# Last feed-forward: up and down in three passes over split values, 128 positions a core

### What is the reference?

```python
for layer in range(2):
    h = rms_norm(x, mix_norm_g[layer])
    x = x + mixer(h)          # layer 0: conv + attention, layer 1: gated spatial MLP
    h = rms_norm(x, ffn_norm_g[layer])
    x = x + conv_ffn(h, ...)

def conv_ffn(h, w_gate, w_up, dw_w, dw_b, w_down):      # 1024 -> 2816 -> 1024
    g = causal_dwconv(h @ w_gate, dw_w, dw_b)           # 3 taps over positions
    return (jax.nn.silu(g) * (h @ w_up)) @ w_down
```

### Which lines change?

In the last feed-forward alone, h and the up and down weights are split into a high and a low part and multiplied in three fp32r passes. The tokens stand in TensorE and up to 512 weight columns move, so the up product comes out by token: ScalarE scales it, TensorE turns it back by 128x128 transposes, and the hidden block is split too and stands for the down product. Each 128x1024 weight tile costs one ScalarE copy and one VectorE subtraction, into four slots; one up and one down tile are dealt to each block, and down lags by three blocks. The gate stays plain with 130 columns. The residual x is put into the accumulators by identity matmuls; the output is stored by token. A core now owns the positions 2 to 129 of its 130 (the last core's last two are the first two of the sequence), which adds small instructions for those columns: `last_convs` ahead of the first key weight splits, a four-column product in every gate block of both feed-forwards, and a second SiLU instruction. For weights the stream order of the last part is changed to fit.

```diff
+GROUPS, LAG = (FB + 3) // 4, 3
+UPS = range(1, FB - 3)
...
+def up_tile(b):
+    return 1 + (b - 1) // 4, (b - 1) % 4
...
+LAST, USED = [("g", 0), ("u", 0, 0), ("u", 0, 1)], [("u", 0, t) for t in range(4)]
+for b in range(1, FB + LAG):
+    if b in UPS:
+        j, t = up_tile(b)
+        if t % 2 == 0:
+            LAST.append(("u", j, t // 2))
+        USED.append(("u", j, t))
+    if b < FB and b % 2 == 0:
+        LAST.append(("g", b // 2))
+    if b >= LAG:
+        if (b - LAG) % 2 == 0:
+            LAST.append(("d", (b - LAG) // 2))
+        USED.append(("d", b - LAG))
+LAST_PAIR = {what: P_FFN1 + i for i, what in enumerate(LAST)}
+NPAIRS = P_FFN1 + len(LAST)
+USE = {what: i for i, what in enumerate(USED)}
+SPLIT_PAIR = [(LAST_PAIR[(*what[:-1], what[-1] // 2)], what[-1] % 2) for what in USED]
...
+LAST_SLOTS = 4
+HIGH_AT = {b: (LAST_SLOTS + 2 * b, LAST_SLOTS + 2 * b + 1) for b in range(FB - 3)}
+HIGH_AT.update({FB - 3: (len(USED) - 2,), FB - 2: (len(USED) - 1,)})
+LOW_AT = {b: (LAST_SLOTS + 2 * b - 1, LAST_SLOTS + 2 * b) for b in range(1, FB - 2)}
+LOW_AT.update({0: (LAST_SLOTS,), FB - 2: (len(USED) - 1,)})
...
@@ -807,7 +881,88 @@
                         mm = pe.matmul(bank(GO_BANKS[m % 4], 0, OUT), weights(pair, i, k), u[:, b, :], start=b == 0, stop=b == GB - 1)
...
                     mm.then_inc(w_used, 1)
-            ffn(1)
+            def last_gate(b):
+                pair = LAST_PAIR["g", b // 2]
+                landed(pair)
+                if b >= 2:
+                    pe.wait_ge(g_ext, FB + b - 1)
+                else:
+                    pe.wait_ge(x_add, 2 * KB + 3)
+                plain(pair, b % 2, bank(b % 2, 0, OUT), hn, 2, MIX,
...
+            def residual():
+                for m in range(KB):
+                    pe.matmul(bank(5 + m // 4, m % 4 * P, (m % 4 + 1) * P), x[:, m, 4:MIX], ident[:], start=m % 4 == 0, stop=False)
+            def token_roots():
+                pe.wait_ge(st_exp, 5)
+                pe.matmul(bank(7, 0, 1), rstdN[:, 4:MIX], ident[:, 0:1], start=True, stop=True).then_inc(rt_done, 1)
+            def split_ready(i):
+                pe.wait_ge(f_lo, i + 1)
+                return wh1[i % LAST_SLOTS], wl1[i % LAST_SLOTS]
+            def last_up(j, t):
+                if t == 0:
+                    if j == 0:
+                        pe.wait_ge(ul_done, 1)
+                    elif j >= 2:
+                        pe.wait_ge(ut_done, j - 1)
+                n = P * group_size(j)
+                per = 1024 // n
+                w = split_ready(USE["u", j, t])
+                for kk in range(per):
+                    k, ks = per * t + kk, slice(kk * n, (kk + 1) * n)
+                    mm = passes(bank(up_bank(j), 0, n), (uh[:, k, :], ul[:, k, :]), (w[0][:, ks], w[1][:, ks]), k == 0, k == KB - 1)
+                mm.then_inc(f_used, 1)
+            def last_turn(j):
+                pe.wait_ge(ut_done, j + 1)
+                if j == 1:
+                    pe.wait_ge(rt_in, 1)
+                elif j >= 2:
+                    pe.wait_ge(f_hid, 4 * (j - 1))
+                for i in range(group_size(j)):
+                    mm = pe.transpose(bank(turned_bank(j), i * P, (i + 1) * P), ut[:, j % 2, i * P:(i + 1) * P], ident[:])
+                mm.then_inc(ut_turn, 1)
+            def last_down(b, half, w):
+                ks = slice(half * HALF, (half + 1) * HALF)
+                return passes(bank(5 + half), (hidh[:, b % 4, :], hidl[:, b % 4, :]), (w[0][:, ks], w[1][:, ks]), False, b == FB - 1)
+            for b in range(FB):
+                if b in UPS:
+                    last_up(*up_tile(b))
+                last_gate(b)
+                if b == 0:
+                    norm_stats(3)
+                    residual()
+                    for t in range(4):
+                        last_up(0, t)
+                    token_roots()
+                elif b == 1:
+                    last_turn(0)
+                elif b % 4 == 0:
+                    last_turn(b // 4)
+                if b >= LAG:
+                    w = split_ready(USE["d", b - LAG])
+                    pe.wait_ge(f_hidl, b - LAG + 1)
+                    for half in range(2):
+                        mm = last_down(b - LAG, half, w)
+                    mm.then_inc(f_used, 1)
+            for half in range(2):
+                for b in range(FB - LAG, FB):
+                    w = split_ready(USE["d", b])
+                    pe.wait_ge(f_hidl, b + 1)
+                    mm = last_down(b, half, w)
+                    if half:
+                        mm.then_inc(f_used, 1)
+                    elif b == FB - 1:
+                        mm.then_inc(f_down, 1)
...
-                b0 = FB * f
-                norm_root(2 * f + 1)
-                act.preload_act_table_set(SILU)
-                for b in range(FB):
-                    dw = C_DW + 4 * (b0 + b)
-                    act.wait_ge(g_out, b0 + b + 1)
-                    act.activation(tC[:, b % 2, :], tG[:, b % 2, 2:MIX], ACT.Identity, scale=col(dw + 2), bias=col(dw + 3)).then_inc(g_tap2, 1)
-                    act.wait_ge(g_tap0, b0 + b + 1)
-                    act.activation(tC[:, b % 2, :], tC[:, b % 2, :], ACT.Silu).then_inc(g_silu, 1)
-
-            ffn(0)
+            def gate_tap(b, n):
+                dw = C_DW + 4 * b
+                act.wait_ge(g_ext, b + 1)
+                act.activation(tC[:, b % 2, 0:n + 2], tG[:, b % 2, 2:n + 4], ACT.Identity, scale=col(dw + 2), bias=col(dw + 3)).then_inc(g_tap2, 1)
...
+                if i >= LAST_SLOTS:
+                    act.wait_ge(f_used, i - LAST_SLOTS + 1)
+                else:
+                    act.wait_ge(y_f, GB)
+                act.activation(wh1[i % LAST_SLOTS][:], ring[SLOT[pair]][:, half * 1024:(half + 1) * 1024], ACT.Copy).then_inc(f_hi, 1)
+            def up_out_last(j):
+                n = P * group_size(j)
+                if j == 0:
+                    act.wait_ge(rt_done, 1)
+                    act.activation(rtok[:], bank(7, 0, 1), ACT.Copy).then_inc(rt_in, 1)
+                    act.wait_ge(rt_in, 1)
+                if j >= 2:
+                    act.wait_ge(ut_turn, j - 1)
+                act.wait_ge(f_used, USE["u", j, group_size(j) - 1] + 1)
+                act.activation(ut[:, j % 2, 0:n], bank(up_bank(j), 0, n), ACT.Copy, scale=rtok[:, 0:1]).then_inc(ut_done, 1)
+            def hidden_high(b):
+                act.wait_ge(f_hid, b + 1)
+                if b >= 4:
+                    act.wait_ge(f_used, USE["d", b - 4] + 1)
+                act.activation(hidh[:, b % 4, :], hidf[:, b % 2, :], ACT.Copy).then_inc(f_hidh, 1)
             for m in range(KB):
                 norm_square(3, m, KB + 3 + m + 1)
-            ffn(1)
+                if 1 <= m <= LAST_SLOTS:
+                    last_split(m - 1)
+            act.wait_ge(hn_done, 3 * KB)
+            act.activation(uh[:], hn[:, :, 4:MIX], ACT.Copy).then_inc(uh_done, 1)
+            norm_root(3)
+            act.preload_act_table_set(SILU)
+            for b in range(FB):
+                if b == 1:
+                    up_out_last(0)
+                elif b and b % 4 == 0:
+                    up_out_last(b // 4)
+                gate_tap(FB + b, P)
+                for i in HIGH_AT.get(b, ())[0:1]:
+                    last_split(i)
+                gate_silu(FB + b, P)
+                for i in HIGH_AT.get(b, ())[1:2]:
+                    last_split(i)
+                if b == 1:
+                    hidden_high(0)
+                if b:
+                    hidden_high(b)
+            act.wait_ge(f_used, len(USED))
+            act.activation(result[:, HALF:D], bank(6), ACT.Copy).then_inc(res_done2, 1)
...
+            def last_convs():
+                w = par[:, C_CONVW:C_CONVW + CB * TAPS].rearrange("p (m k) -> p m k", k=TAPS)
+                dve.wait_ge(live_in, 16)
+                dve.tensor_tensor(cmask[:], a[:, :, OUT:GLU], liveB[:, MIX:].unsqueeze(1).broadcast_to([P, CB, TAPS + 1]), ALU.mult).then_inc(cx_step, 1)
+                for j in range(2):
+                    dve.wait_ge(cx_step, 2 * j + 1)
+                    dve.tensor_tensor(cprod[:], cmask[:, :, j:j + TAPS], w, ALU.mult).then_inc(cx_step, 1)
+                    dve.wait_ge(cx_step, 2 * j + 2)
+                    dve.tensor_reduce(cex[:, :, j], cprod[:], mybir.AxisListType.X, ALU.add).then_inc(cx_step, 1)
+                dve.wait_ge(cx_step, 5)
+                for j in range(2):
+                    dve.tensor_tensor(cex[:, :, j], cex[:, :, j], par[:, C_CONVB:C_CONVB + CB], ALU.add).then_inc(cx_step, 1)
             def query_out(p):
...
             taps(8)
             glu_out(3)
             gated(3)
...
+            dve.wait_ge(cv_tap, DVE_TAPS)
+            dve.wait_ge(cx_step, 7)
+            dve.tensor_copy(acc[:, :, OUT:MIX], cex[:]).then_inc(cx_step, 1)
...
-            def ffn(f):
-                t0 = (T_FFN0, T_FFN1)[f]
-                b0 = FB * f
```

(183 more changed lines are left out.)

73 lines of the change are left out of this document (39 added, 34 removed).

### What did one profiled run look like?

One profiled execution on the slowest core, in us unless ns is written; L12 is line 12 of the kernel. 1 busy time (PEld: TensorE's weight loads), 2 busy tenths in 40 slices (PEclk: granted clock), 3 DMA queues, 4 the chain that ended last, 5 costly groups with the idle time before them and its releaser, 6 DMA issues.

```text
span 493.7 us, 9105 instructions; the slowest of 8 cores (489.3 to 493.7 us)
## 1 busy us (share of the span) xinstructions
PE 470.9 (95%) x3842; PEld 452.6 (92%) x3842; DVE 194.2 (39%) x581; ACT 133.8 (27%) x279; POOL 34.2 (7%) x79
## 2 busy tenths in 40 slices
PE   4989999999998999999999999999999999999992
PEld 3989996767998999999999999999999999999991
DVE  3459866877123323223324223552113322332331
ACT  4358535543523111111113312212112111111110
POOL 4000000000017600000000200000110000000000
PEclk9999999999999999999999999999999999999997
DMA  8999323312499999999999999999996999900004
GB/s 228 333 336 310 125 85 97 96 29 85 130 306 334 327 333 334 327 339 331 332 340 332 336 338 340 333 334 333 303 313 191 285 293 301 287 15 1 1 0 43
DMA packets 19112, 117.69 MB, mean 238 GB/s; under 512 B 2176, under 2 KB 3456, under 8 KB 5888
## 3 DMA queue, kind: packets, MB, share of 16 engines
q1 hardware_dynamic: 18352, 115.48, 73.4%
q10 hardware_dynamic: 720, 1.64, 1.2%
HBM read 116.58 MB, written 0.53 MB: 237 GB/s over the span
## 4 chain that ended last, share of the span: by engine, by line
PE 86%; DVE 4%; DMA 4%; ACT 3%; issue 1%; DVEq 0%; SPq 0%
PE ps L457 44%; PE ps L715 16%; PE ps L462 11%; PE ps L807 6%; DMA ring<-wstream 4%; PE ps L677 3%; DVE acc L1077 1%; PE ps L550 1%; PE ps L662 1%; PE ps L573 1%; PE ps L772 1%; PE ps L584 1%; ACT L1004 1%; DVE wl L1038 0%; DVE hn L1203 0%
## 5 line engine op out<-in xcount | busy, mean ns | idle before, releaser
L457 PE MATMUL ps<-hn,ring 128*128 128x130 f32 (+1 forms) x1920 | 226.4, 276 | 1.5 <-issue 0.9
L457 PEld LDWEIGHTS ps<-hn,ring 128*128 128x128 f32 x1920 | 220.4, 191 | 2.4 <-issue 1.2
L715 PE MATMUL ps<-hid,ring 128*128 128x130 f32 x704 | 85.6, 275 | 1.5 <-DVE hid L1236 1.5
L715 PEld LDWEIGHTS ps<-hid,ring 128*128 128x128 f32 x704 | 81.9, 191 | 1.8 <-issue 1.8
L1008 ACT ACTIVATE tC<-tG,par 128x130 f32<-128x130 f32 x44 | 21.8, 495 | 148.6 <-DVE tG L1225 148.6
L1225 DVE TENSOR_TENSOR tG<-ps,rstdN 128x132 f32<-128x132 f32 (+1 forms) x44 | 13.0, 295 | 120.5 <-PE ps L457 115.8
L1077 DVE SCALAR_TENSOR_TENSOR acc<-a,par,acc 128x132 f32<-128x132 f32 x120 | 33.7, 350 | 0.3 <-ACT acc L849 0.3
L807 PE MATMUL ps<-u,ring 128*128 128x130 f32 x256 | 28.8, 275 | 0.0
L807 PEld LDWEIGHTS ps<-u,ring 128*128 128x128 f32 x256 | 28.7, 190 | 0.0
L457 PE MATMUL ps<-hf,ring 128*128 128x162 f32 (+1 forms) x128 | 20.5, 325 | 7.3 <-DMA ring<-wstream 7.3
L457 PEld LDWEIGHTS ps<-hf,ring 128*128 128x128 f32 x128 | 19.8, 214 | 7.5 <-DMA ring<-wstream 7.5
(11 more groups left out here) (174 smaller groups left out, 424.8 us busy)
## 6 DMA issues: line engine op xcount, KB each, us to landing
ring<-wstream SPq DMA_DIRECT2D x101, 1024.0 KB, 21.6
xr<-xo SPq DMA_DIRECT2D x4, 608.0 KB, 16.1
bm<-bias ACTq DMA_DIRECT2D x5, 320.0 KB, 3.2
ring<-wstream SPq DMA_DIRECT2D x2, 512.0 KB, 7.8
ringk<-wstream SPq DMA_DIRECT2D x1, 1024.0 KB, 17.1
ringv<-wstream SPq DMA_DIRECT2D x1, 1024.0 KB, 20.7
bm<-bias SPq DMA_DIRECT2D x3, 320.0 KB, 20.1
wspr<-wsp SPq DMA_DIRECT2D x1, 512.0 KB, 4.3
```

Of the source, the lines that this page charges most:

```text
L457: mm = pe.matmul(out, weights(n, half, k), src[:, k, c0:c1], start=k == 0, stop=k == KB - 1)
L715: mm = pe.matmul(down_bank(m), weights(pair, b % 2, m), hid[:, b % 2, :], start=b == 0 and m % 3 == 0, stop=last)
```

### What were the times without the change?

| | |
|---|---|
| measured, median of 3 | 494.2 us (494.18 to 494.38) |
| the profiled execution | 495.41 us; span of its slowest core 493.7 us, all cores 489.3 to 493.7 |
| TensorE busy | 470.9 us, 95% |
| VectorE busy | 194.2 us, 39% |
| ScalarE busy | 133.8 us, 27% |
| read from memory | 116.58 MB, 237 GB/s over the span |
| plain products with hn (L457), half records | 1920, mean 276 ns |
| down products (L715), half records | 704, mean 275 ns |
| ScalarE first tap (L1008), SiLU (L1010) | 44 each, mean 495 and 312 ns |
| chain that ended last | PE 86%, DVE 4%, DMA 4%, ACT 3% |

### What happened to the run time?

New time over old: 0.9839, so faster.

The kernel after takes 486.23 us (486.06 to 486.54) against 494.19 us in the same session: 0.9839 of before, 95% interval 0.9822 to 0.9856, so 8.0 us less. The slowest core's span falls from 493.7 to 484.8 us, but the eight cores, once 489.3 to 493.7, now end between 479.4 and 484.8.

A forecast was written before the change was run, and what follows sets the result against it. The prediction took TensorE to bound the last feed-forward, with VectorE and ScalarE deciding how much of the 12 us saving arrives. It summed -6 + 1.8 - 0.5, some 4.5 us less, to 489.5 us, range 483 to 497.

The forecast's parts named there:

- the feed-forward giving 6 us: Last feed-forward: TensorE's sum falls by 12 us, of which about 6 reach the kernel time.
- the store half a microsecond: End of the kernel: storing the output by token gives back about 0.5 us.
- early small work taking 1.8: Outside the last feed-forward: `last_convs` adds about 1.5 us, longer small steps at the first feed-forward's end 0.3 us.
- The step on the VectorE loop: Steady blocks, last feed-forward: VectorE's loop, laid end to end with waits, is about 4.65 us, a tie with TensorE's 4.6.
- wait for gate banks from block 1 on: Last feed-forward, blocks 1 and 2: VectorE full, TensorE short at 3.1 us; it waits, a lag of about 4 us never recovered.
- TensorE's own work: Last feed-forward: 116 us of matmuls become 104 us with triples, residual matmuls and transposes, 12 less.
- the 1 to 2 forecast: End of the last feed-forward: another 1 to 2 us pass before the last hidden block.
- new VectorE work ahead of the key weights: Ahead of the key splits: `last_convs` puts about 1.8 us on VectorE, costing the kernel about 1.5 us.
- the small steps after it: First feed-forward: its longer small steps hide behind TensorE, save 0.3 us at its end.

### Why the time fell by 8 us, and which steps of the forecast held

The forecast was 489.5 us (483 to 497), with the feed-forward giving 6 us, the store half a microsecond, and early small work taking 1.8. Measured: 486.2. The direction and the size of the largest term held; the store and the early part did not come as it had them.

**The main cause is the last feed-forward.** The forecast: 128 positions in three fp32r passes of 512 columns cost 0.69 us where four plain matmuls cost 0.88, which, less what is added, saves TensorE 12 us, of which half arrives. From the end of the output projection to the last down product the traces show 119.7 us before and 112.8 to 114.5 after. Two kernels that differ by it and its small additions alone (the old one with its result stored in long rows, ratio to before 0.9926; the new one with the mask inside the parameters, 0.9808; each beside the old kernel in its own session) lie 0.9881 apart, 5.9 us, give or take 1.3. This term was right in size.

**The step on the VectorE loop was wrong.** It laid VectorE's durations and ScalarE's queue end to end, found 4.65 us against TensorE's 4.6, and let TensorE wait for gate banks from block 1 on, about 4 us that are not recovered. No wait for a gate bank is in the trace. Most VectorE instructions start before the one ahead has ended (a 1.22 us subtraction is followed 1.14 us later, a 0.29 us product 0.21 us later), so the loop takes 4.15 us and VectorE waits 0.4 to 1.0 us for TensorE in most blocks. One more addition of 0.42 us in each of 16 blocks cost the kernel 1.5 us (0.3 to 2.7), not 6; VectorE's wait for TensorE in the middle 45 us fell from 4.9 to 1.3 us and TensorE stayed fully busy.

**The lost half of the gain lies at the two ends.** TensorE's own work was forecast to fall from 116 to 104 us. It fell from 118.6 (119.7 less 1.1 of waits) to 106.5, by a kernel that makes hardly any low parts and needs 108.8 us with 2.3 of waits. Both sums were some 2.5 us short, and the saving of 12 came whole: 12.1. Before, the shortfall is mainly that a plain matmul takes 0.224 us over the whole stage where the forecast had 0.22; after, it was not taken apart. What ate half of the saving are waits: on core 5 1.1 us for the low part of the weights that block 2 uses first, 0.8 in block 4 for ScalarE's copy of a group to be transposed, 2.0 in block 20 for ScalarE's copy of the last group and 1.3 for the last hidden block (1.3 to 1.9 over the cores, within the 1 to 2 forecast), and 0.4 of issue; and a half clock, 1.2 GHz, for some 4 us, worth some 1.7. Making that copy one block earlier moved the waits rather than removed them: 484.7 us, ratio 0.9830 against 0.9839, the last hidden block waiting 2.1 us and the half clock behind it. Cutting VectorE's subtractions for the low parts to 8 of 1024 columns took most of them together, 3.8 us (ratio 0.9761). So the end is set by VectorE's and ScalarE's queue, but the steady blocks by TensorE. That the forecast also had half of the saving lost is therefore partly luck: it laid some 4 us to a wait in the steady blocks that does not exist.

By the Trainium skill's page "TensorE: Matmul & The Clock Gate", section "What's actually happening", the array's clock is gated to 1.2 GHz after idleness and has only two levels. The traces agree on the level: passes 0.43 us apart after a wait of about 2 us against 0.23. They show it behind some such waits and not behind others: core 2 went through waits of 2.0 and 1.9 us with every pass behind them at full clock.

**The store was mis-sized, 0.5 us forecast.** The old kernel wrote 1024 rows of 520 bytes per core, the last store landing 8.7 us after its issue on the slowest core; the new one writes 256 rows of 2 KB, landing in 2.0 us. Storing the old kernel's result in 384 rows of 1560 and 1040 bytes, and nothing else, brought 3.6 us (ratio 0.9926, 0.9911 to 0.9941). The forecast took its 0.5 us from no row of the stores.

The Trainium skill's page "DMA: Bandwidth & Descriptors", section "Specifications", asks for at least 512 bytes in a transfer for line rate. By that, the old rows would be just long enough; the traces here do not agree for eight cores that store at once, since rows two to three times as long took the last landing on the slowest core from 8.7 to 3.2 us.

**The early loss was given to the wrong thing.** The forecast charged 1.5 us to new VectorE work ahead of the key weights. In the new kernel with its mask inside the parameters, the key passes start at 35.9 to 36.2 us, as in the old kernel with long rows (35.5 to 36.3), so that work costs nothing there, and the small steps after it cost 0.4 us up to the end of the output projection, where 0.3 was forecast. The loss is the mask's own broadcast transfer, which the change puts ahead of the third pair of weights and for which the forecast had no term. On four of the eight cores the DMA rate then falls for some 5 us (47 to 118 GB/s between 14 and 16 us, against 292 or more on the others), everything later starts 2 to 4 us late, and the slowest core sets the time. With the mask carried in the rows of the parameters, the same bytes and no transfer of its own, the eight cores end within 0.8 us of each other (481.0 to 481.8 instead of 479.4 to 484.8) and the kernel takes 1.5 us less than with it (0.9808 against 0.9839; the intervals leave 0.2 to 2.9, and the slowest core's span fell by 2.3 to 3.0). Five of the eight kernels profiled load the mask early, and 18 of their 40 cores show the dip; of the 24 cores of the other three none does. That the forecast's 1.5 us equals what the mask cost is luck. Why some cores are hit and others not was not settled.

In sum: -5.9 (feed-forward and small steps) - 3.6 (store) + 1.5 (mask) = -8.0 us. The three are taken from ratios that multiply to the measured one by construction, so that they add up proves nothing; each part rests on the one edit that isolates it, and each is known to about 1 us.

### What carries over to other kernels?

Count a loop of short instructions by the distances between their starts, not by their durations laid end to end, before calling an engine the limit; then look for waits at the two ends of the stage. When a change touches the layout of an output or moves a small transfer, look at the packets and the time to landing of that transfer in the profile: here they were worth 3.6 and about 1.5 us, beside 5.9 for the rewritten stage. And compare the cores with each other: a loss that hits some cores only is a full loss of time.

### What was not expected of the hardware?

- The same moved transfer cost 0.7 us in the old kernel (0.2 to 1.2) and 1.5 in the new one (0.2 to 2.9), so that the times alone do not tell the two apart. In the old one, cores 3 us late finished their small-row stores in about 5 us, others in up to 9; with rows of 1560 and 1040 bytes every core needs 3.5 to 4.5 us from the last matmul.
- A broadcast of one 528 or 656 byte row to 128 partitions, 66 or 82 KB, ahead of bulk loads cuts a core's DMA rate to half or less for some 5 us on some cores (18 of 40, 47 to 181 GB/s between 14 and 16 us) and leaves others alone (256 or more). Which cores are hit changes from kernel to kernel.
- Half clock does not follow every wait of one length. In the new kernel core 5 had it right behind a 1.99 us wait in block 20; core 0 went through the same wait at full clock (1.00 from 470 to 474 us) and had it behind the last wait, of 1.9 us (0.63 from 478 to 482 us); on core 2 neither wait was followed by it. Without most low parts, waits of 0.8 and 1.1 us were followed by none on seven of eight cores (mean clock 1.000).
